# Gated layer of a state-space block: one more token tile multiplied in float32 during the scan, and the skip term folded into the in-pair table

## The diff under test

- While TensorE would otherwise go on to the outputs of the second half of the tokens, it also multiplies token tile 0 of the second block of step 0 in float32 (`early_products`). Units 0 to 3 are read from the ring `w_raw`, which already held them for the rounding; units 4 to 7 are loaded additionally into `more` and `lnrow` (the places of `Ddiag` and `K0`), once the last skip products have been made, and again later as before for the other token tile.
- Both pieces of `outputs` for the second half of the tokens now follow behind these products, and all of token tile 1 of the first block follows behind both pieces. Before, the second piece of `outputs` stood between the first two units of that token tile and the rest.
- Behind the scan, the second block of step 0 has three-fold products for token tile 1 alone. The result of token tile 0 stands in another bank, so the bias of step 0 is added in two VectorE instructions for each block.
- The skip term is added into the in-pair table `K0` by 16 VectorE instructions during the projection ahead of the scan, so `outputs_inside` has two products for each feature tile in place of three.

```diff
@@ -181,6 +181,7 @@
         uT = at("uT", "uT", [P, KT, SEQ])
         glu_raw = [at(f"glu_raw{n}", ("aT_hi", "aT_lo")[n % 4 // 2], [P, UK, NB], plus=n // 4 * 8 * K + n % 2 * 4 * K)
                    for n in range(KT // UK)]
+        early_raw_w = [at(f"early_raw_w{n}", ("more", "lnrow")[n // 2], [P, UK, NB], plus=n % 2 * 4 * K) for n in range(RING)]
 
         st = at("st", "w_hi", [P, CHUNKS, 2, 4, 2, 8])
         Btab = [[at(f"B{d}_{ri}_tab", w, [P, KT, P], plus=ri * 8 * K) for ri in range(2)] for d, w in ((0, "aT_hi"), (1, "aT_lo"))]
@@ -282,6 +283,8 @@
 
         T_full, T_hi, T_free = sem("T_full"), sem("T_hi"), sem("T_free")
         rope_ready, rows_landed, row_used = sem("rope_ready"), [sem("rows_landed0"), sem("rows_landed1")], sem("row_used")
+        early_landed, early_used, inside_done = [sem(f"early_landed{n}") for n in range(RING)], sem("early_used"), sem("inside_done")
+        pair_skipped = sem("pair_skipped")
         glub_landed, sigmoid_done = sem("glub_landed"), sem("sigmoid_done")
         xn_ready, scale_ready, h_hi, h_ready = sem("xn_ready"), sem("scale_ready"), sem("h_hi"), sem("h_ready")
         var_ready, std_ready = sem("var_ready"), sem("std_ready")
@@ -536,6 +539,10 @@
 
             return M[:, 0] if j % 2 else PS[0][:, 1]
 
+        def gated_bank(s, t):
+
+            return (M[:, 0] if t == 0 else PS[1][:, 1]) if s else PS[0][:, t]
+
         def inputs_read(n):
 
             return (2 * n, 2 * n) if n < 3 else (8, 8) if n == 3 else (10 + 4 * (n - 4), 8)
@@ -634,6 +641,12 @@
                 row, col = k * UK * P, glu.col[0]
                 sp.dma_start(glu_raw[k][:], glu.w[row:row + UK * P, col:col + NB].rearrange("(k p) n -> p k n", p=P)
                              ).then_inc(raw_landed[k], 16)
+
+            def early_unit(k):
+
+                row, col = k * UK * P, glu.col[1]
+                sp.dma_start(early_raw_w[k - RING][:], glu.w[row:row + UK * P, col:col + NB].rearrange("(k p) n -> p k n", p=P)
+                             ).then_inc(early_landed[k - RING], 16)
 
             def x_chunk(g):
 
@@ -689,8 +702,14 @@
                             sp.wait_ge(col_used, glu_after(n - r.units))
                         else:
                             sp.wait_ge(w_lo_ready, rounded(u - RING))
+                            if r is glu and i == 0:
+                                sp.wait_ge(early_used, n - r.units - RING + 1)
                         if not whole(r, i, n // r.units):
                             w_unit(r, i, n)
+                        if r is glu and i == 0 and n == r.units + RING - 1:
+                            sp.wait_ge(inside_done, 1)
+                            for k in range(RING, r.units):
+                                early_unit(k)
                         if r.dense and i * r.per + n >= 2:
                             for q_, k in ada_units(r, 0, i * r.per + n - 2):
                                 if r is glu and (q_, k) == (EARLY, 0):
@@ -1213,6 +1232,11 @@
                 V.tensor_copy(bcol[:, at_], modcol[:, half * KT // 2:(half + 1) * KT // 2]).then_inc(scale_ready, 1)
 
 
+            def add_skip(f):
+
+                V.scalar_tensor_tensor(out=K0[:, f], in0=ident[:], scalar=dcol[:, f:f + 1], in1=K0[:, f], op0=ALU.mult, op1=ALU.add
+                                       ).then_inc(pair_skipped, 1)
+
             vec.sem_inc(rope_ready, 1)
             for ri in range(2):
                 V.memset(Ctab[0][ri][:], 0.0).then_inc(c_zeroed, 1)
@@ -1674,8 +1698,13 @@
                     vec.wait_ge(w_used, product(r, i, s))
                     if s == 0:
                         vec.wait_ge(glub_landed, i * 32 + 32)
-                    V.tensor_tensor(stg[s][:], PS[s][:], glub[:, s].unsqueeze(1).to_broadcast([P, TOK, NB]), ALU.add
-                                    ).then_inc(ps_free[s], 1)
+                    if i:
+                        V.tensor_tensor(stg[s][:], PS[s][:], glub[:, s].unsqueeze(1).to_broadcast([P, TOK, NB]), ALU.add
+                                        ).then_inc(ps_free[s], 1)
+                    else:
+                        for t in range(TOK):
+                            ins = V.tensor_tensor(stg[s][:, t], gated_bank(s, t), glub[:, s], ALU.add)
+                        ins.then_inc(ps_free[s], 1)
                 if r.kind == "glu" and s == 1:
                     vec.wait_ge(ps_free[1], full)
                     link(V.tensor_tensor(stg[1][:], stg[0][:], stg[1][:], ALU.mult))
@@ -1723,6 +1752,11 @@
                         if n == 12:
                             front_columns(1)
                         lo_to(n, 2, filled_to(r))
+                        if n == 2:
+                            vec.wait_ge(pair_masked, 4)
+                        if 2 <= n < 10:
+                            add_skip(2 * n - 4)
+                            add_skip(2 * n - 3)
                         if n in (14, 16):
                             h_low(n // 2 - 5)
                         for c, kk in ada_units(r, 0, n):
@@ -2008,10 +2042,8 @@
             def outputs_inside(n, f):
 
                 c0 = PIECES[n][1]
-                for d in range(2):
-                    MM(outputs_place(n, f, d), Ddiag[:, f], uT[:, f, 2 * c0 + d:2 * (c0 + HALF) - 1 + d:2],
-                       start=f % 4 == 0 and d == 0, stop=False)
-                MM(outputs_place(n, f, 1), K0[:, f], uT[:, f, 2 * c0 + 1:2 * (c0 + HALF):2], start=False, stop=False)
+                MM(outputs_place(n, f, 0), Ddiag[:, f], uT[:, f, 2 * c0:2 * (c0 + HALF) - 1:2], start=f % 4 == 0, stop=False)
+                return MM(outputs_place(n, f, 1), K0[:, f], uT[:, f, 2 * c0 + 1:2 * (c0 + HALF):2], start=False, stop=False)
 
             def outputs(n, f):
 
@@ -2039,8 +2071,23 @@
                 pe.wait_ge(raw_landed[k], 16)
                 for kk in range(UK):
                     kt = k * UK + kk
-                    ins = MM(PS[0][:, t], uT[:, kt, tok], glu_raw[k][:, kk], start=kt == 0, stop=kt == KT - 1)
+                    ins = MM(gated_bank(0, t), uT[:, kt, tok], glu_raw[k][:, kk], start=kt == 0, stop=kt == KT - 1)
                 return ins
+
+            def early_products(k):
+
+                u = glu.unit + glu.units + k
+                if k < RING:
+                    pe.wait_ge(w_landed[u % RING], ((rounded(u) - 1) // RING + 1) * 16)
+                    raw = w_raw[:, u % RING]
+                else:
+                    pe.wait_ge(early_landed[k - RING], 16)
+                    raw = early_raw_w[k - RING]
+                for kk in range(UK):
+                    kt = k * UK + kk
+                    ins = MM(gated_bank(1, 0), uT[:, kt, 0:P], raw[:, kk], start=kt == 0, stop=kt == KT - 1)
+                if k < RING:
+                    ins.then_inc(early_used, 1)
 
             def s5():
 
@@ -2059,6 +2106,7 @@
                     if 4 <= n < 7:
                         units(2)
                 pe.wait_ge(diag_ready, 2)
+                pe.wait_ge(pair_skipped, KT)
                 for half, read in ((1, 20), (0, 24)):
                     pe.wait_ge(bu_read_act, read)
                     for f in range(8 * half, 8 * half + 8):
@@ -2084,19 +2132,18 @@
                 gate(3)
                 pe.wait_ge(gelu_done, 2)
                 for f in range(8, KT):
-                    outputs_inside(3, f)
+                    ins = outputs_inside(3, f)
+                ins.then_inc(inside_done, 1)
                 for k in range(glu.units):
                     whole_products(k, 0)
-                pe.wait_ge(rec, rec_after(0, CHUNKS - 1))
-                for f in range(8):
-                    outputs(2, f)
                 pe.wait_ge(gate_done, 4)
-                for k in range(2):
-                    whole_products(k, 1).then_inc(w_used, 1)
-                pe.wait_ge(rec, rec_after(1, CHUNKS - 1))
-                for f in range(8, KT):
-                    outputs(3, f)
-                for k in range(2, glu.units):
+                for k in range(glu.units):
+                    early_products(k)
+                for half in range(2):
+                    pe.wait_ge(rec, rec_after(half, CHUNKS - 1))
+                    for f in range(8 * half, 8 * half + 8):
+                        outputs(2 + half, f)
+                for k in range(glu.units):
                     if k == 4:
                         turn_row(2, M[:, 1], late_row)
                     whole_products(k, 1).then_inc(w_used, 1)
@@ -2201,13 +2248,13 @@
                     pe.wait_ge(h_ready, r.h0 + 4 * (TOK - 1 if t is None else t) + k // 2 + 1)
                 return hT_hi, hT_lo
 
-            def products(r, s, k, t, u, hi, lo, begin=0, end=None):
+            def products(r, s, k, t, u, hi, lo, begin=0, end=None, into=None):
 
                 tok = slice(t * P, (t + 1) * P)
                 for kk in range(UK):
                     kt = k * UK + kk
                     for m, (a_, b_) in enumerate(((hi, high(u)), (hi, low(u)), (lo, high(u)))):
```

(4 more changed lines are left out.)

## What the kernel has to compute

```python
def s5_mixer(h, in_w, ..., d_skip, glu_w, glu_b):
    u = h @ in_w
    bu = einsum('gnp,blgp->lbgn', b_bar, ug)              # ug: u in 128 groups of 16
    _, states = associative_scan(combine, (a_seq, bu))    # over the 256 tokens
    y = real(einsum('gpn,lbgn->blgp', cmat, states)).reshape(Bsz, L, D)
    y = y + d_skip * u
    z = gelu(y) @ glu_w + glu_b                           # 2048 x 4096
    val, gate = split(z, 2, axis=-1)
    return val * sigmoid(gate)
```

## Where the time went without the edit

| | |
|---|---|
| time, 3 runs | 2454.55 us median (2453.98 to 2456.91) |
| profiled execution, first to last instruction | 2451.8 us |
| TensorE busy | 2392.4 us (98%) |
| VectorE busy | 1858.5 us (76%) |
| ScalarE busy | 1042.5 us (43%) |
| moved by DMA | 627.39 MB, mean 256 GB/s |
| chain that ended last, by engine | TensorE 89%, VectorE 6%, DMA 3%, ScalarE 1% |

### One profiled run, no edit

The page is one execution under the profiler, slowest core; times in us unless marked ns, Lnnn a source line. Parts: engine busy times, 40 slices in busy tenths (PEclk is TensorE's granted clock), DMA queues, the critical chain, the costliest instruction groups (busy, mean ns, idle before and its releaser), DMA issues.

```text
span 2451.8 us, 33451 instructions
## 1 busy us (share of the span) xinstructions
PE 2392.4 (98%) x12649; PEld 1924.4 (78%) x12649; DVE 1858.5 (76%) x2994; ACT 1042.5 (43%) x1242; POOL 35.3 (1%) x67
## 2 busy tenths in 40 slices
PE   7997999999999999999999999999999999999998
PEld 5584578878888888888878888777888888888886
DVE  8369979878878887888878987887777754455457
ACT  5353134454434444344454434555544334443442
POOL 0000000000000000000000000000000000000000
PEclk9999999999999999999999999999999999999999
DMA  9978759679989997898758877646788666666674
GB/s 376 399 252 322 277 178 325 228 234 346 311 279 311 341 309 259 293 333 301 255 158 291 285 251 229 201 138 190 253 299 282 220 197 189 189 189 191 195 219 142
DMA packets 311664, 627.39 MB, mean 256 GB/s; under 512 B 26608, under 2 KB 27024, under 8 KB 311504
## 3 DMA queue, kind: packets, MB, share of 16 engines
q1 hardware_dynamic: 306576, 611.27, 73.7%
q0 software_dynamic: 4288, 13.90, 2.1%
q10 hardware_dynamic: 640, 0.08, 0.0%
HBM read 623.05 MB, written 2.10 MB: 255 GB/s over the span
## 4 chain that ended last, share of the span: by engine, by line
PE 89%; DVE 6%; DMA 3%; ACT 1%; issue 1%; SPq 0%; DVEq 0%; ACTq 0%
PE psB L2210 41%; PE psA L2210 40%; PE psT L1776 1%; DVE prod L1484 1%; PE psM L1808 1%; DMA col_raw<-in_ada_w 1%; DVE st L1495 1%; DVE tmp L1489 1%; PE psM L1819 1%; DMA w_raw<-in_dsa_out_w 0%; DMA w_raw<-in_s_in_w 0%; PE psA L2042 0%; DVE w_lo L1151 0%; DMA w_raw<-in_ffn_w_in 0%; DVE w_lo_more L1151 0%
## 5 line engine op out<-in xcount | busy, mean ns | idle before, releaser
L1151 DVE TENSOR_TENSOR w_lo<-w_raw,w_hi 128x1024 fp32r<-128x1024 f32 x732 | 893.4, 1224 | 466.9 <-ACT w_hi L807 462.3
L807 ACT ACTIVATE w_hi<-w_raw 128x1024 fp32r<-128x1024 f32 x732 | 775.4, 1061 | 1097.9 <-PE psB L2210 498.5
L2210 PE MATMUL psB<-w_hi,hT_hi 128*128 128x512 f32 x1040 | 407.4, 392 | 1.0 <-ACT partial L1092 0.9
L2210 PE MATMUL psB<-w_hi,hT_lo 128*128 128x512 f32 x1040 | 405.0, 389 | 0.0
L2210 PE MATMUL psB<-w_lo,hT_hi 128*128 128x512 f32 x1040 | 404.8, 389 | 0.0
L2210 PE MATMUL psA<-w_hi,hT_hi 128*128 128x512 f32 x1008 | 397.7, 395 | 4.3 <-DVE w_lo L1151 4.0
L2210 PE MATMUL psA<-w_hi,hT_lo 128*128 128x512 f32 x1008 | 392.8, 390 | 0.0
L2210 PE MATMUL psA<-w_lo,hT_hi 128*128 128x512 f32 x1008 | 392.5, 389 | 0.0
L1168 DVE SCALAR_TENSOR_TENSOR ada_acc<-ada_raw,csil,ada_acc 128x512 f32<-128x512 f32 x465 | 347.8, 748 | 14.3 <-DVE ada_acc L1168 0.9
L2210 PEld LDWEIGHTS psB<-w_hi,hT_hi 128*128 128x128 f32 x1040 | 195.2, 188 | 46.9 <-issue 2.8
L2210 PEld LDWEIGHTS psA<-w_hi,hT_hi 128*128 128x128 f32 x1008 | 189.2, 188 | 51.2 <-issue 7.1
(11 more groups left out here) (374 smaller groups left out, 2325.3 us busy)
## 6 DMA issues: line engine op xcount, KB each, us to landing
w_raw<-in_ffn_w_in SPq DMA_DIRECT2D x352, 512.0 KB, 4.6
ada_raw<-in_ada_w SPq DMA_DIRECT2D x496, 256.0 KB, 5.5
w_raw<-in_ffn_w_out SPq DMA_DIRECT2D x176, 512.0 KB, 4.7
col_raw<-in_ada_w SPq DMA_DIRECT2D x128, 512.0 KB, 7.6
w_raw<-in_dsa_in_w SPq DMA_DIRECT2D x112, 512.0 KB, 4.6
w_raw<-in_s_glu_w SPq DMA_DIRECT2D x56, 512.0 KB, 5.8
w_raw<-in_s_in_w SPq DMA_DIRECT2D x32, 512.0 KB, 8.3
w_raw<-in_dsa_out_w SPq DMA_DIRECT2D x32, 512.0 KB, 5.1
```

Source lines behind the costliest of these rows:

```text
L807: nc.scalar.activation(high(u), w_raw[:, u % RING], ACT.Copy).then_inc(w_hi_ready, 1)
L1151: V.tensor_tensor(low(u), w_raw[:, u % RING], high(u).bitcast(F32), ALU.subtract).then_inc(w_lo_ready, 1)
L2210: ins = MM(PS[s][:, t, 0:r.width], a_[:, kt, tok], b_[:, kk, 0:r.width], start=kt == begin and m == 0, stop=kt == (end or r.units * UK) - ...
```

## A guess before measuring

The prediction took TensorE as the limit on either side of the scan, which runs on VectorE. It summed 8.4 us delay, less 1.5 gained, plus 0.3 for additions, to about +7 us: 2461.5 us, range 2454 to 2465.

## On the chip

About level: a run takes 0.23% more time than it did.

| | before | changed |
|---|---|---|
| time, 20 runs each | 2453.68 us median (2451.48 to 2456.91) | 2459.14 us median (2454.45 to 2462.56) |
| ratio, 95% interval | | 1.0023 [1.0017, 1.0028] |
| profiled execution, first to last instruction | 2451.8 us | 2456.9 us |
| TensorE busy | 2392.4 us | 2392.2 us |
| VectorE busy | 1858.5 us | 1862.5 us |

The change made the kernel slower by 5.5 us, 0.23%. TensorE's busy time is the same, although 13.8 us of float32 products came and 18.0 us went (7.1 us of skip products, 10.9 us of three-fold products): from the start of the second block to the layer's end it fell by 7.2 us only, from 149.5 to 142.4 us, since the products there now stand further apart behind each wait, some of them at half the clock.

The account below looks back on a forecast made before the run.

Parts of the forecast that it names:

- the delay ahead: Up to the scan's end on TensorE: 13.9 us of float32 products less 5.5 us free room, so 8.4 us later.
- the gain behind: Behind the scan: of 10.9 us of three-fold products removed from TensorE, 1.5 us counted in the sum as gained.
- the 0.3 us given to the additions into the table: In the projection: VectorE's additions into the in-pair table cost perhaps 0.5 us, entered in the sum as 0.3 us.
- products in a full stretch move everything behind them: Before both output pieces: added float32 products exceed TensorE's free room, so the second piece and everything behind start 8.4 us later.
- the room that the fold makes: Ahead of the scan's end: one of three small products dropped per feature tile, 0.22 us for 16 tiles, 3.6 us.
- the fold alone gains nothing, since it only lengthens a wait: Ahead of the scan's end: 3.6 us less TensorE work only lengthens its idle time; 2453.5 to 2455 us expected.
- of the 10.9 us taken out behind the scan only 1 to 2 come back: Second block's halved three-fold products: TensorE will wait for low parts, so only 1 to 2 us are gained.
- The reason given for it: Behind the first block: VectorE works nearly back to back from 343.39 us to beyond 357.08, and none of it goes away.
- The way to the other side: Second block: rounding keeps up, all 10.9 us gained, 2452 us, not slower; chances faster 0.05, same 0.2.

## Looking back

### Why the prediction was right, and where its terms were off

- The forecast was 2461.5 us and slower by about 7 us; measured were 2459.14 us, slower by 5.5 us, a ratio of 1.0023 [1.0017, 1.0028]. The main cause: 13.8 us of float32 products were put ahead of the end of the scan, into a stretch that TensorE already filled but for 1.9 us, and what they save behind the scan gives next to nothing back. With the early products but without the fold of the skip term the kernel took 2465.69 us; with the fold alone 2453.63 us, against 2453.42 us for the kernel before beside it. The mechanism was right. That the number came so near is in part luck: the delay ahead was forecast 2.3 us too long (8.4, measured 6.1), the gain behind 0.9 us too large (1.5, measured 0.6), and the 0.3 us given to the additions into the table is a cost that no run shows.
- The step "products in a full stretch move everything behind them" held. The second block's three-fold products began at 342.37 us in place of 336.27: 6.1 us later (one pair of profiles, known to some 2 us), where the forecast said 8.4. The term that was mis-sized is the room that the fold makes. The forecast counted the small products of one half of the tokens, 16 feature tiles times 0.22 us, 3.6 us; they are made for both halves, 7.1 us of TensorE work in all. In the changed kernel the float32 products began 5.3 us earlier than before: 3.4 us came from the second half's small products, as forecast, and 1.9 us because the conditioning products ahead of them ended earlier. The first half's saving lies ahead of those, but TensorE waits there for conditioning loads, and over five profiles with the fold that stretch was between 3 us shorter and 1 us longer than without it; so the 1.9 us are not sure to come again. In the median the changed kernel without the fold was 6.5 us slower than with it, known to some 4 us. The other 0.5 us of the difference lie in the stretch from the float32 products to the second block; they were not followed up.
- The step "the fold alone gains nothing, since it only lengthens a wait" was part of the sum and held: TensorE's idle time ahead of the scan's end grew from 1.9 to 5.7 us, and the time stayed (ratio 1.0001 [0.9992, 1.0009]). The same fold is worth nothing measurable where TensorE waits for the scan, and several microseconds where it is full.
- The step "of the 10.9 us taken out behind the scan only 1 to 2 come back" held, and the gain was smaller still: from the start of the second block to the layer's end the trace has 149.54 us before and 148.97 after, 0.57 us. With these 10.9 us of products put back the kernel took 2459.22 us, the same. TensorE spent 6.3 us of them in waits for low parts, of which 2.4 us at the fifth unit of the second block and 2.1 us at the fourth unit of the third were the longest, and about 4 us in products that followed more slowly behind the waits, some of them at a granted clock of 0.50.
- The reason given for it was too simple. The forecast made VectorE's row of low parts, conditioning sums and block ends the holder. VectorE is indeed busy almost without a gap from 349.54 to 369.14 us. But with seven eighths of most conditioning additions left out the changed kernel still took 2458.28 us: VectorE then waited 1.7 and 0.9 us for high parts, and ScalarE up to 2.8 us for weights. I read two chains of about the same length from this; no run separates them. One is VectorE's own work, 5.2 us of it the block's end, behind which the next low part stands. The other is the weights' way through a ring of four: a load starts when the low part four units earlier is made, and its high part started 3.8 to 6.3 us behind that for the first four units. In the changed kernel DMA stood still from 343 to 349 us (share 0.02): the ring was full, and SyncE issued no load between 335.7 and 350.8 us, when the first new low part was made. Shortening one chain shows the other. Which of them would still hold TensorE if both were short stays open: with seven eighths of most conditioning loads left out too the weights came only 0.3 to 1.4 us sooner, and the kernel took 2457.67 us, within its interval the same.
- The way to the other side, that the rounding keeps up with the halved block and all comes back, did not happen: low parts came 1.8 to 3.1 us apart in the halved block, where TensorE would take 1.36 us a unit (six products of 0.227 us).

### What to carry to other kernels

Work can be moved into the shadow of another engine only as far as the engine that gets it is idle there: sum the gaps in that stretch first, and count what is over as added to the path. What it saves at the other end is worth only what the next limit leaves; here TensorE began to wait for low parts as soon as it had less to do, and 10.9 us less of its work were worth 0.6 us. A saving that measures nothing alone (the fold) can still pay for a part of another change, so test the parts one by one and together. And a saving that lies ahead of waits for loads may be waited again, so read from several profiles how much of it arrives.

### What the runs showed of the hardware

Short waits of TensorE sometimes cost more than their length. In the changed kernel with seven eighths of most conditioning additions left out its products stood 0.227 us apart ahead of the wait of 3.06 us that ended at 371.75 us, and 0.42 to 0.43 us apart from 373.11 to 376.10 us. These are its windows behind the wait (window; length, and busy us with counts of PE, PEld, DVE, ACT, POOL; then the granted clock, DMA share, GB/s):

```profile
372.00:374.00 2.00, 2.00 (x8) 1.53 (x8) 2.00 (x4) 0.18 (x1) 0.00 (x0) 0.72 0.68 139
374.00:376.00 2.00, 2.00 (x6) 1.61 (x5) 1.51 (x3) 1.06 (x1) 0.00 (x0) 0.50 1.02 356
376.00:378.00 2.00, 2.00 (x9) 1.60 (x9) 1.36 (x3) 1.06 (x1) 0.00 (x0) 0.93 0.92 314
```

Seven products at nearly twice the time cost 7 x 0.2 = 1.4 us, half of the wait once more. From the fourth unit of the third block to the layer's end that run took 120.77 us with no further wait of TensorE, 1.6 us more than the kernel before (119.20 us). The run with the conditioning loads cut in the same way too, whose wait at the same place was 2.75 us and whose clock stayed at 1.00 behind it, took 119.16 us. So the length of a wait does not settle it: in the changed kernel a wait of 2.43 us was followed by a granted clock of 0.50 and one of 2.09 us was not, and in the changed kernel without the fold one of 2.40 us was not either. The Trainium skill, in "TensorE: Matmul & The Clock Gate", Part 1, says that the gate passes either half of the pulses or all of them; the 0.50 and the nearly doubled spacing agree with that, and 0.72 and 0.93 are means over windows that hold both.
